# Seventeen raw weight buffers and three high-part buffers in the expert stage

**Trace summary.** One profiled execution on the slowest core, in us unless ns is written; L12 is line 12 of the kernel. 1 busy time (PEld: TensorE's weight loads), 2 busy tenths in 40 slices (PEclk: granted clock), 3 DMA queues, 4 the chain that ended last, 5 costly groups with the idle time before them and its releaser, 6 DMA issues.

```text
span 1344.6 us, 17921 instructions
## 1 busy us (share of the span) xinstructions
PE 1296.5 (96%) x7449; PEld 977.2 (73%) x7449; DVE 797.0 (59%) x806; ACT 630.3 (47%) x560; POOL 6.0 (0%) x8
## 2 busy tenths in 40 slices
PE   8999999999999999999999999989999999999993
PEld 7979999999999787873468883357886346887340
DVE  7965665656799789951078871038883008885100
ACT  5457444343597566740067750047771017774000
POOL 0100000000000000000000000000000000000000
PEclk9999999999999999999999999999999999999997
DMA  8731555455364799999999999999999999999992
GB/s 279 225 126 53 164 164 170 144 191 182 114 212 157 300 413 406 375 323 405 409 409 412 409 410 413 407 412 412 409 411 413 412 407 410 414 409 409 412 410 106
DMA packets 151954, 427.59 MB, mean 318 GB/s; under 512 B 8753, under 2 KB 67761, under 8 KB 137521
## 3 DMA queue, kind: packets, MB, share of 16 engines
q1 hardware_dynamic: 151856, 426.26, 82.9%
HBM read 424.07 MB, written 1.05 MB: 316 GB/s over the span
## 4 chain that ended last, share of the span: by engine, by line
PE 83%; DMA 6%; DVE 5%; ACT 3%; SPq 2%; issue 1%; DVEq 0%; ACTq 0%
PE P L1767 59%; PE P L2215 12%; PE P L2239 3%; DMA raw<-in_moe_w_gate 3%; PE P L2101 2%; DMA spare_raw<-in_moe_w_down 2%; SPq L669 2%; DVE raw_lo L1513 1%; PE P L2157 1%; DVE over_gates_lo L1513 1%; PE P L1919 1%; ACT whi L984 1%; DVE raw_lo L1135 1%; PE P L1904 1%; ACT whi L735 1%
## 5 line engine op out<-in xcount | busy, mean ns | idle before, releaser
L1767 PE MATMUL P<-whi,xe_hi 128*128 128x512 f32 x504 | 194.3, 401 | 8.2 <-DVE raw_lo L1513 5.7
L1767 PE MATMUL P<-hn_hi,whi 128*128 128x272 f32 (+1 forms) x640 | 186.3, 291 | 3.0 <-DVE hn_lo L1159 1.9
L1767 PE MATMUL P<-hn_hi,raw_lo 128*128 128x272 f32 (+1 forms) x640 | 184.4, 288 | 0.0
L1767 PE MATMUL P<-hn_lo,whi 128*128 128x272 f32 (+1 forms) x640 | 184.1, 288 | 0.0
L1513 DVE TENSOR_TENSOR raw_lo<-raw,whi 128x2048 fp32r<-128x2048 f32 x73 | 165.8, 2288 | 20.5 <-ACT whi L984 20.2
L1767 PE MATMUL P<-whi,xe_lo 128*128 128x512 f32 x448 | 177.9, 397 | 0.0
L1135 DVE TENSOR_TENSOR raw_lo<-raw,whi 128x2048 fp32r<-128x2048 f32 (+4 forms) x71 | 147.9, 2102 | 38.5 <-ACT whi L735 38.3
L984 ACT ACTIVATE whi<-raw 128x2048 fp32r<-128x2048 f32 x73 | 139.8, 1917 | 47.5 <-PE P L1767 41.7
L1513 DVE TENSOR_TENSOR over_gates_lo<-over_gates_raw,whi 128x2048 fp32r<-128x2048 f32 x64 | 145.8, 2289 | 22.7 <-ACT whi L984 22.3
L984 ACT ACTIVATE whi<-over_gates_raw 128x2048 fp32r<-128x2048 f32 x64 | 122.6, 1917 | 52.4 <-PE P L1767 42.6
L1741 DVE TENSOR_TENSOR hb<-silu,P 128x512 f32<-128x512 f32 (+1 forms) x16 | 9.9, 621 | 217.4 <-PE P L2215 217.4
(11 more groups left out here) (304 smaller groups left out, 2072.4 us busy)
## 6 DMA issues: line engine op xcount, KB each, us to landing
raw<-in_moe_w_up SPq DMA_DIRECT2D x49, 1024.0 KB, 18.5
raw<-in_moe_w_gate SPq DMA_DIRECT2D x49, 1024.0 KB, 18.6
raw<-in_moe_w_down SPq DMA_DIRECT2D x49, 1024.0 KB, 16.4
over_gates_raw<-in_moe_w_gate SPq DMA_DIRECT2D x42, 1024.0 KB, 18.2
over_gates_raw<-in_moe_w_up SPq DMA_DIRECT2D x42, 1024.0 KB, 18.2
over_gates_raw<-in_moe_w_down SPq DMA_DIRECT2D x42, 1024.0 KB, 18.0
spare_raw<-in_moe_w_up SPq DMA_DIRECT2D x14, 1024.0 KB, 18.4
spare_raw<-in_moe_w_down SPq DMA_DIRECT2D x14, 1024.0 KB, 17.6
```

Of the source, the lines that this page charges most:

```text
L1767: last = pe.matmul(dst, lhs, rhs, start=start and n == 0, stop=stop and n == 2)
```

**Old kernel.**

- median of 3 runs: 1345.83 us (1345.68 to 1346.14)
- the profiled execution: 1346.43 us, its span 1344.6 us
- PE / PEld busy: 1296.5 us (96%) / 977.2 us (73%)
- DVE / ACT busy: 797.0 us (59%) / 630.3 us (47%)
- HBM read: 424.07 MB, 316 GB/s over the span
- DMA, slices 15 to 39 of 40: 323 to 414 GB/s
- one load of 1 MB of gate weights: 18.6 us from issue to landing, median
- one low part, DVE L1513: 2288 ns mean
- one high part, ACT L984: 1917 ns mean

**Task.**

```python
def moe_swiglu(x, router_w, w_gate, w_up, w_down):      # x: 256 tokens that matter, D = 1024
    logits = (xf @ router_w).astype(jnp.float32)
    top_vals, top_idx = lax.top_k(logits, TOP_K)         # TOP_K = 2 of N_EXPERTS = 8
    top_w = jax.nn.softmax(top_vals, axis=-1)
    gates = jnp.sum(jax.nn.one_hot(top_idx, N_EXPERTS) * top_w[..., None], axis=1)
    for e in range(N_EXPERTS):                           # D_FF_EXPERT = 3584
        y = y + gates[:, e:e + 1] * swiglu(xf, w_gate[e], w_up[e], w_down[e])

def swiglu(x, w_gate, w_up, w_down):
    return (jax.nn.silu(x @ w_gate) * (x @ w_up)) @ w_down
```

**Change tried.** The ring has 17 raw buffers and three high-part buffers: the buffer that held the fourth high part is now a raw one. With MOE_HI go LAG (2 instead of 3) and the number of high and low parts that are made ahead of the first item (READY, READY_LO: 3 instead of 4). The further chunks are a loop behind one branch instead of four branches with a body each; there the buffer numbers start anew in each chunk.

```diff
-MOE_RAW = 16
+MOE_RAW = 17
 HI = 6
-MOE_HI = 4
+MOE_HI = 3
...
 LAG = MOE_HI - 1
...
-READY, READY_LO = MOE_HI, 4
+READY, READY_LO = MOE_HI, min(4, MOE_HI)
...
-                    elif first and k == 6 + RAW:
-                        sp.wait_ge(unit_used, U_MOE - 1)
+                    elif first and k < MOE_RAW - 2:
+                        sp.wait_ge(unit_used, U_MOE - (MOE_RAW - 2 - k))
...
-            def split_item_hi(b, k):
-
-                i = item_of(b)
-                act.wait_ge(moe_full[slot(i, k)], landed(i, k))
-                if b[0] == 0 and k < MOE_HI:
+            def split_item_hi(i, b, k, further=False):
+
+                act.wait_ge(moe_full[slot(i, k, further)], landed(i, k, further))
+                if further and k < MOE_HI:
+                    act.wait_ge(unit_used, nth(i, PER_ITEM, U_MOE))
+                elif k >= MOE_HI:
+                    act.wait_ge(unit_used, nth(i, PER_ITEM, U_MOE + k - MOE_HI + 1))
+                elif i == 0:
                     act.wait_ge(unit_used, U_OUT_O + k + 1)
-                elif k < MOE_HI:
+                else:
                     act.wait_ge(unit_used, U_MOE + PER_ITEM * (item_of((b[0] - 1, 0)) + 1) + k - MOE_HI + 1)
...
             extra = pe.value_load(head_i[0:1, 0:1], min_val=0, max_val=MAX_EXTRA)
-            for j in range(MAX_EXTRA):
-                with pe.If(extra > j):
-                    if j == 0:
-                        pe.wait_ge(acc_added, 4 * NE)
-                        gather(NE, CHUNK)
-                    large(NE + j, (NE // 2 + j, 0), False, False, False, whole=True)
+            with pe.If(extra > 0):
+                pe.wait_ge(acc_added, 4 * NE)
+                gather(NE, CHUNK)
+                with pe.Fori(NE, extra + NE) as i:
+                    large(i, (i, -NE // 2), False, False, False, whole=True)
```

More of the change, by code:

```diff
@@ L254, in trunk_kernel @@
         spare = [(U_OUT_O + j) % HI for j in range(MOE_HI, HI)]
[L255 to L258, removed]
+        spare_raw = []
+        for j in spare:
+            base[0] = whi_top + 4 * WIDTH * j
+            spare_raw.append(sb(f"spare_raw{j}", [128, WIDTH]))
         base[0] = whi_top + 4 * WIDTH * HI
@@ L398, in trunk_kernel @@
         moe_raw = (over_gates_raw + [raw[(U_MOE + j) % RAW] for j in range(RAW)]
-                   + [spare_raw[0], over_xb_raw, spare_raw[1]])
+                   + [*spare_raw[:-1], over_xb_raw, spare_raw[-1]])
         moe_raw_lo = (over_gates_lo + [raw_lo[(U_MOE + j) % RAW] for j in range(RAW)]
-                      + [whi[spare[0]], over_xb_lo, whi[spare[1]]])
+                      + [*(whi[j] for j in spare[:-1]), over_xb_lo, whi[spare[-1]]])
         assert len(moe_raw) == MOE_RAW
@@ L552, in lo, with slot, landed, moe_hi @@
             return raw_lo[u % RAW][:, :]
[L554 to L558, removed]
-        def item_of(b):
[L561 to L567, removed]
+        def slot(i, k, further=False):
+            return k % MOE_RAW if further else (PER_ITEM * i + k) % MOE_RAW
+        def landed(i, k, further=False):
+            if not further:
+                return 16 * ((PER_ITEM * i + k) // MOE_RAW + 1)
+            s = k % MOE_RAW
+            before, each = len(range(s, NE * PER_ITEM, MOE_RAW)), len(range(s, PER_ITEM, MOE_RAW))
+            return nth(i, 16 * each, 16 * (before + k // MOE_RAW + 1 - NE * each))
+        def item_of(b):
+            return 2 * b[0]
+        def moe_hi(b, k, further=False):
+            return whi[(U_OUT_O + (k if further else PER_ITEM * b[0] + k) % MOE_HI) % HI]
+        def moe_lo(b, k, further=False):
+            return moe_raw_lo[slot(2 * b[0], k, further)][:, :]
         def tile_of(rows, n):
@@ L653, in _, with load_expert @@
                       .rearrange("e (q p j) m -> e q p j m", p=128, j=2) for s in range(STEPS)]
-            def load_expert(i, e, first=False):
+            def load_expert(i, e, first=False, further=False):
                 def load(k, src, kk):
@@ L661, in load @@
                         sp.wait_ge(unit_used, U_MOE + (k - 6) - RAW + 1)
-                    elif first and k == 6 + RAW:
-                        sp.wait_ge(unit_used, U_MOE - 1)
+                    elif first and k < MOE_RAW - 2:
+                        sp.wait_ge(unit_used, U_MOE - (MOE_RAW - 2 - k))
                     elif first and k < MOE_RAW:
                         sp.wait_ge(unit_used, U_MOE)
+                    elif further and k < MOE_RAW:
+                        sp.wait_ge(unit_used, nth(i, PER_ITEM, U_MOE))
                     else:
                         sp.wait_ge(unit_used, nth(i, PER_ITEM, U_MOE + k - MOE_RAW + 1))
-                    sp.dma_start(moe_raw[slot(i, k)][:, :].rearrange("p (k m) -> p k m", k=kk), src)\
-                        .then_inc(moe_full[slot(i, k)], 16)
+                    sp.dma_start(moe_raw[slot(i, k, further)][:, :].rearrange("p (k m) -> p k m", k=kk), src)\
+                        .then_inc(moe_full[slot(i, k, further)], 16)
                 for s in range(STEPS + 1):
@@ L692, in _ @@
             extra = sp.value_load(head_i[0:1, 0:1], min_val=0, max_val=MAX_EXTRA)
-            for j in range(MAX_EXTRA):
-                with sp.If(extra > j):
-                    load_expert(NE + j, expert_of(NE + j))
+            with sp.If(extra > 0):
+                with sp.Fori(0, extra) as j:
+                    load_expert(j + NE, expert_of(j + NE), further=True)
             for n in range(4):
@@ L972, in _ @@
                     after(d)
-            def split_item_hi(b, k):
-                i = item_of(b)
-                act.wait_ge(moe_full[slot(i, k)], landed(i, k))
-                if b[0] == 0 and k < MOE_HI:
+            def split_item_hi(i, b, k, further=False):
[5 more added lines that the diff above has]
+                elif i == 0:
                     act.wait_ge(unit_used, U_OUT_O + k + 1)
-                elif k < MOE_HI:
+                else:
                     act.wait_ge(unit_used, U_MOE + PER_ITEM * (item_of((b[0] - 1, 0)) + 1) + k - MOE_HI + 1)
-                else:
-                    act.wait_ge(unit_used, U_MOE + PER_ITEM * i + k - MOE_HI + 1)
-                act.activation(moe_hi(b, k)[:, :], moe_raw[slot(i, k)][:, :], ACT.Copy).then_inc(hi_ready, 1)
+                act.activation(moe_hi(b, k, further)[:, :], moe_raw[slot(i, k, further)][:, :], ACT.Copy).then_inc(hi_ready, 1)
             for k in range(3):
@@ L988, in _ @@
                     act.preload_act_table_set("sqrt_and_others")
-                split_item_hi((0, 0), k)
+                split_item_hi(0, (0, 0), k)
             def turned_copy(c, half):
@@ L1072, in large @@
                     if not (first and k < READY):
-                        split_item_hi(b, k)
+                        split_item_hi(i, b, k, whole)
                     if after_small and k == FINISH_AT:
@@ L1114, in _ @@
             extra = act.value_load(head_i[0:1, 0:1], min_val=0, max_val=MAX_EXTRA)
-            for j in range(MAX_EXTRA):
-                with act.If(extra > j):
-                    if j == 0:
-                        xe_high(NE)
-                    large(NE + j, (NE // 2 + j, 0), False, False, whole=True)
+            with act.If(extra > 0):
+                xe_high(NE)
+                with act.Fori(NE, extra + NE) as i:
+                    large(i, (i, -NE // 2), False, False, whole=True)
         @block.vector
@@ L1508, in _, with split_item_lo @@
                     after(d)
-            def split_item_lo(b, k):
+            def split_item_lo(b, k, further=False):
                 dve.wait_ge(hi_ready, of_large(b, PER_ITEM, splits(U_MOE - 1) + k + 1))
-                dve.tensor_tensor(moe_lo(b, k), moe_raw[slot(item_of(b), k)][:, :], moe_hi(b, k)[:, :].bitcast(F32),
+                dve.tensor_tensor(moe_lo(b, k, further), moe_raw[slot(item_of(b), k, further)][:, :],
+                                  moe_hi(b, k, further)[:, :].bitcast(F32),
                                   ALU.subtract).then_inc(lo_ready, 1)
@@ L1680, in finish_low @@
             def finish_low(b):
-                dve.wait_ge(ys_hi_ready, b[0] + 1)
+                dve.wait_ge(ys_hi_ready, of_large(b, 1, 1))
                 dve.tensor_tensor(ys_lo[:, :].rearrange("p (b n) -> p b n", b=2), P[:, 4:6, :],
@@ L1698, in large @@
                     if not (first and k < READY_LO):
-                        split_item_lo(b, k)
+                        split_item_lo(b, k, whole and not after_small)
                     if first and k == 8:
@@ L1726, in large @@
                     turn_low(b, STEPS - 1)
-                    xe_low((b[0] + 1, 0))
+                    xe_low((b[0], b[1] + 1))
                     finish_low(b)
@@ L1753, in _ @@
             extra = dve.value_load(head_i[0:1, 0:1], min_val=0, max_val=MAX_EXTRA)
[L1754 to L1757, removed]
-                    large(NE + j, (NE // 2 + j, 0), False, False, False, whole=True)
+            with dve.If(extra > 0):
```

(6 more changed lines are left out.)

**Outcome.** The edit saved 0.97% of the run time.

| | before | after |
|---|---|---|
| median | 1345.76 us (1344.23 to 1346.14, 4 runs) | 1332.30 us (1331.65 to 1333.41, 4 runs) |
| ratio to before | | 0.9903, 95% interval 0.9886 to 0.992 |
| span of the profiled execution | 1344.6 us | 1330.8 us |
| last load of weights lands | 1321.50 us | 1318.97 us |
| last addition to the output ends | 1328.06 us | 1325.53 us |

The change makes the kernel 1% faster, 13.5 us, where no change was forecast. The last two rows say where to look: the stream of weights and all the arithmetic end 2.5 us earlier, the span 13.8 us. The other 11.3 us lie behind the last arithmetic instruction.

The account below looks back on a forecast made before the run. The prediction took the stream of expert weights to bound the kernel, running freely after a standstill at 590 to 600 us. It summed 1345.8 - 2.6 + 3.1 = 1346.3 us, range 1343.6 to 1350.0 us.

Parts of the forecast that it names:

- The step that failed: At TensorE's branches over unused further chunks: claimed they aren't taken and cost nothing visible; no time was added.
- a short tail: After the last load lands at 1321.5 us: claimed only a little work follows; no size given.
- What bounds the stage: Weight stream to the end: after the first large item's last unit, used at 600.3 us, 1 MB lands every 2.56 us.
- The seventeenth buffer: At the first large item's last unit: loader is one load further, minus 2.56 us, once, not per item.
- The third high part instead of a fourth: Before the first large item's end: one 2.29 us low part moves behind the routing, plus 2.2 to 3.5 us.
- The added stalls: In the first large item: more stall where VectorE's product and turned copies fall between splits, up to 1.3 us.
- The sum of the buffers: Whole kernel: minus 2.6 us for the raw buffer and plus 3.1 us for the high part, forecast as no change.
- The rival named in the prediction: Large items: three high parts don't cover TensorE, first ends 7 us late, kernel 1350.3 us; no chance of its own.

**Why the prediction was wrong: four branches of TensorE at the very end.**

**The main cause.** The kernel before ends with four branches, one for each possible further chunk. None is needed in this run, and to pass over a body an engine jumps behind it. On TensorE, whose body is 42 units of 12 matmuls with a weight load each, about a thousand instructions by this count, each jump took 4.0 to 5.2 us, 19.0 us in all, from 1325.0 us to the end of the span. One branch instead of four leaves 3.8 us, which is over before the stores of the output have landed. With the further chunks in a loop behind one branch and the buffers as before, the kernel took 1332.55 us against 1345.30 us (ratio 0.9904, interval 0.9887 to 0.992), which is the whole gain; with the new buffers and the four branches as before it took 1344.59 us (ratio 0.9997, interval 0.9988 to 1.0007). That it was TensorE's branches shows in a kernel in which these alone were nested and the other engines kept their four: 1332.06 us in its one execution. The traces put the gain behind the last addition at 11.3 to 11.6 us; the medians' 12.75 us has an interval of 10.8 to 15.2 us, so the two agree.

**The step that failed** was this: "The branches aren't taken and cost nothing that I can see." They are taken, over the bodies, and what they cost was in the trace. The prediction followed the chain of waits, whose last piece ended at 1328.06 us, took what came behind for "a short tail", and did not ask about the 16.5 us to the end of the span at 1344.6 us. Stores explain about 5 us of them: in the kernel after, the last addition ends at 1325.53 us and the span, with the same four stores, at 1330.8 us. The remaining 11 us are the branches', and most of the gain of 13.5 us. The range ended at 1343.6 us and left no room for it, and the chance of a gain over 0.2% had been set at 0.05.

**What bounds the stage.** The prediction said that the stream of weights sets when the arithmetic ends, and that the first large item's last unit sets when the stream runs free. In this the runs agree with it: with three high parts instead of four, and nothing else, that unit was used 2.0 us later, the last load landed 1.6 us later and the time rose by 2.2 us, though 720 us of work lie between. The unit's time is the firm one of these: it was used between 601.62 and 601.74 us in the three kernels with three high parts, and between 598.90 and 600.28 us in the four with four. The landing of the last load differed by 2.6 us among those four, so that a single pair of traces would not show 1.6 us.

**The seventeenth buffer.** Priced at minus 2.56 us, one load, once. With seventeen raw buffers instead of sixteen, the rest equal, the time fell from 1334.73 to 1332.30 us, by 2.43 us (four runs each, 1334.61 to 1336.29 and 1331.65 to 1333.41 us), and the last load landed 2.42 us earlier.

**The third high part instead of a fourth.** Priced at plus 2.2 to 3.5 us. With three instead of four, the ring equal, the time rose from 1332.55 to 1334.73 us, by 2.18 us: the bottom of that range, below the 3.1 us that went into the sum. It is the one low part that moved: VectorE makes three in a row, 6.69 us, near 487 us, where it made two. The added stalls that the forecast put on top, up to 1.3 us, did not come.

**The sum of the buffers** was forecast as plus 0.5 us and is minus 0.25 us (1332.55 to 1332.30 us) with one branch and minus 0.7 us (1345.30 to 1344.59 us) with four, both within noise. So this half of the change was read rightly but for the added stalls, and it is the half that moves nothing. The rival named in the prediction, that three high parts no longer cover TensorE in a large item, so that the first one ends 7 us late and the kernel takes 1350.3 us, did not show: the first item ended at 601.62 us, 1.3 us later than in the trace of before, and in every 100 us from 600 to 1300 us the kernel after moved 404 to 411 GB/s, so the stream never stood still again.

**How the jump costs.** One jump over all four bodies took 3.5 us and the kernel 1332.06 us; four jumps over 16 matmuls each took 1.1 us together and the kernel 1331.68 us (one execution each). So the cost comes with a jump to code far enough away, and did not grow when the distance was four times as long. The Trainium skill (Runtime: NRT & Kernel Launch, Instruction fetch mechanics) states that a taken branch whose target isn't in the window of code at hand has to fetch the target by DMA before it can go on; the traces agree, with 8 packets on instruction queue q8 between 1322 and 1345 us beside the four long jumps of the kernel before, 2 beside one long jump and 1 beside four short ones. The Trainium skill (Advanced Engine Details and Errata, Control Flow Timing) gives a compare-and-branch about 108 ns; the records show 45 to 72 ns on ScalarE and VectorE, 208 to 438 ns on TensorE over short bodies, and 3545 to 5752 ns over long ones, and here the measurement decides. That the jump waits for this code is argued from the packets that go with it, not shown by an experiment of its own. What isn't shown either is at which length of body the jump turns dear: on TensorE only about thirty and about a thousand instructions were tried.

**What to carry to other kernels.**

Lay the end of the chain of waits beside the end of the span before pricing anything: a gap larger than the last stores need is time that no list of busy engines shows, and branches and other sequencer instructions are found by asking for their source line, and are to be judged by when the next one starts as well as by the length of the record. Optional work that is rarely needed belongs behind one branch, as a loop or nested, with the common path meeting a single far jump on each engine; a row of skipped bodies is paid one by one, 4 to 5 us each on TensorE here, and at the end of a kernel nothing hides it. A ring one buffer deeper is worth one load once (2.4 us here), not one per item, and what gives up its place for it can cost as much.

**What the runs showed of the hardware.**

What skipping a body costs need not be in the record of its branch. In the kernel before, SyncE, which issues the loads, has branch records of 45 to 50 ns over bodies of 42 loads, yet the third starts 4.9 us after the second and the fourth 4.8 us after the third, with nothing recorded between. ScalarE's four records last 45 ns each and start at 1324.3, 1324.7, 1324.9 and 1326.8 us; VectorE's last 56 to 72 ns and start between 1327.2 and 1328.1 us. Why some jumps of one engine are followed by such a gap and others aren't was not tested. None of these gaps reaches the end of the kernel: SyncE's stores wait for the additions until 1326.1 us, and the other two are through 16 us before the span ends.
